# Attention kernel on eight cores: where three items' relative bias lies in SBUF, and when it is loaded

**Trace summary.** One profiled execution on the slowest core, in us unless ns is written; L12 is line 12 of the kernel. 1 busy time (PEld: TensorE's weight loads), 2 busy tenths in 40 slices (PEclk: granted clock), 3 DMA queues, 4 the chain that ended last, 5 costly groups with the idle time before them and its releaser, 6 DMA issues.

```text
span 1079.5 us, 15326 instructions; the slowest of 8 cores (1074.1 to 1079.5 us)
## 1 busy us (share of the span) xinstructions
PE 1064.0 (99%) x6040; PEld 892.1 (83%) x6040; DVE 670.5 (62%) x991; ACT 389.1 (36%) x607; POOL 260.6 (24%) x199
## 2 busy tenths in 40 slices
PE   8999999999999999999999999999999999999998
PEld 6688787888888888888888888778877679999998
DVE  5798537576675766687777777846774863232213
ACT  5643333433434243341344447422234454200002
POOL 0013232322324232005143345312131860000000
PEclk9999999999999999999999999999999899999999
DMA  9112321443354154895366542214666455888883
GB/s 261 65 40 78 117 78 56 159 137 113 104 174 135 44 174 137 277 316 167 103 209 213 155 163 83 81 59 125 201 204 181 143 151 175 268 282 286 272 274 122
DMA packets 70399, 172.14 MB, mean 159 GB/s; under 512 B 6836, under 2 KB 26364, under 8 KB 67428
## 3 DMA queue, kind: packets, MB, share of 16 engines
q1 hardware_dynamic: 69280, 168.54, 48.1%
q10 hardware_dynamic: 1048, 2.62, 0.8%
HBM read 141.79 MB, written 30.47 MB: 160 GB/s over the span
## 4 chain that ended last, share of the span: by engine, by line
PE 92%; DMA 4%; DVE 1%; POOL 1%; SPq 1%; issue 0%; ACT 0%; DVEq 0%; ACTq 0%
PE psum L623 64%; PE psum L823 15%; DMA up_raw<-ffn_units 3%; PE psum L947 2%; DMA added_a<-rel_rows 2%; PE psum L888 2%; PE psum L643 1%; PE psum L902 1%; PE psum L918 1%; PE psum L836 1%; PE psum L953 1%; PE psum L1008 1%; PE psum L795 1%; DVE up_lo L568 0%; SPq L2300 0%
## 5 line engine op out<-in xcount | busy, mean ns | idle before, releaser
L623 PE MATMUL psum<-h,up_hi 128*128 128x512 f32 x616 | 190.5, 389 | 1.5 <-DVE up_lo L1511 1.4
L623 PE MATMUL psum<-h,gate_hi 128*128 128x512 f32 x560 | 172.7, 390 | 1.2 <-DVE silu_gate L1637 1.2
L623 PE MATMUL psum<-operand,unit_hi 128*128 128x512 f32 x448 | 138.4, 390 | 0.3 <-DVE x L1740 0.3
L623 PEld LDWEIGHTS psum<-h,up_hi 128*128 128x128 f32 x616 | 115.5, 188 | 26.8 <-issue 2.3
L623 PEld LDWEIGHTS psum<-h,gate_hi 128*128 128x128 f32 x560 | 105.0, 188 | 23.8 <-DVE silu_gate L1637 2.0
L1740 DVE SCALAR_TENSOR_TENSOR x<-psum,x 128x512 f32<-128x512 f32 x144 | 97.6, 687 | 36.3 <-PE psum L623 25.7
L623 PE MATMUL psum<-h,up_lo 128*128 128x512 f32 x304 | 118.3, 389 | 0.0
L623 PE MATMUL psum<-h,gate_lo 128*128 128x512 f32 x280 | 108.9, 389 | 0.0
L623 PEld LDWEIGHTS psum<-operand,unit_hi 128*128 128x128 f32 x448 | 83.7, 188 | 18.8 <-issue 1.1
L623 PE MATMUL psum<-operand,unit_lo 128*128 128x512 f32 x224 | 87.2, 389 | 0.0
L823 PE MATMUL psum<-h_own,plain 128*128 128x136 f32 x608 | 75.3, 279 | 0.0
(11 more groups left out here) (283 smaller groups left out, 2113.0 us busy)
## 6 DMA issues: line engine op xcount, KB each, us to landing
plain<-plain_units SPq DMA_DIRECT2D x64, 512.0 KB, 5.2
w_raw<-plain_units SPq DMA_DIRECT2D x29, 512.0 KB, 4.9
operand<-hidden_parts SPq DMA_DIRECT2D x12, 1024.0 KB, 7.1
up_raw<-ffn_units SPq DMA_DIRECT2D x22, 512.0 KB, 4.6
gate_raw<-ffn_units SPq DMA_DIRECT2D x20, 512.0 KB, 4.7
hidden_differences<-t_rows SPq DMA_DIRECT2D x8, 1024.0 KB, 7.5
operand_raw<-hidden_differences SPq DMA_DIRECT2D x16, 512.0 KB, 5.7
unit_raw<-ffn_units SPq DMA_DIRECT2D x64, 128.0 KB, 4.0
```

The source lines that it names most:

```text
L623: mm = pe.matmul(out, w, m, start=first and n == 0, stop=last and n == 2, skip_group_check=onto)
```

**Old kernel.**

| | us |
|---|---|
| time before, median of 3 (lowest, highest) | 1083.38 (1082.03, 1086.94) |
| the profiled execution's own time | 1081.26 |
| its span, slowest core (cores 1074.1 to 1079.5) | 1079.5 |
| TensorE matmul busy | 1064.0 (99%) |
| VectorE busy | 670.5 (62%) |
| ScalarE busy | 389.1 (36%) |
| GpSimd busy | 260.6 (24%) |
| of the chain that ended last: TensorE, DMA | 92%, 4% |

**Reference program.**

```python
def band_sink_attention(q, k, v, bias, valid, sink):
    scale = HEAD_DIM ** -0.5
    s = jnp.einsum('bnqkgd,bnskd->bnkgqs', q, k).astype(jnp.float32) * scale + bias
    s = jnp.where(valid[None, :, None, None], s, NEG)
    ...
    m = jnp.maximum(s.max(axis=-1, keepdims=True), sk)
    p = jnp.exp(s - m)
    w = p / (p.sum(axis=-1, keepdims=True) + jnp.exp(sk - m))
    return jnp.einsum('bnkgqs,bnskd->bnqkgd', w.astype(v.dtype), v)
```

**Patch.** The biases of items 4, 5 and 7 get places of their own in the area that `h_hi` held; item 6 keeps the ring's place of item 2. Their six DMAs are issued by ScalarE once the last key product is done on TensorE, ahead of the squares of that product's head norm. The two DMAs of item 6 are issued after the exponentials of item 0, where those of item 4 were. Items 4, 5 and 7 count on the semaphores of items 1, 2 and 3. GpSimd's first mask of branch B, which writes over the places of items 4 and 5, waits for item 5's scores to be read.

```diff
--- before.py
+++ after.py
@@ -145,6 +145,7 @@
 
 LATE_ROUNDS, LATE_SPLIT, LATE_FROM = 3, 4, 4
 A_RING = 4
+BIAS_SIGNAL = [0, 1, 2, 3, 1, 2, 0, 3]
 NORM_PIECES = [(r, 0, None) for r in range(N_ROUNDS - LATE_ROUNDS)]
 FIRST_LATE = len(NORM_PIECES)
 for r in range(N_ROUNDS - LATE_ROUNDS, N_ROUNDS):
@@ -379,7 +380,11 @@
         probs, nxt = tensor("probs", [ROWS, 2, 2, TOK], nxt)
         probs_t, nxt = tensor("probs_t", [P, 4, 4, ROWS], nxt)
         mask_b_t, nxt = tensor("mask_b_t", [ROWS, 2, TOK], nxt)
-        kept, nxt = tensor("kept", [P, N_KEPT, OWN], nxt)
+        kept_at = nxt
+        kept, nxt = tensor("kept", [P, N_KEPT, OWN], kept_at)
+        later_bias = {4: h_hi_at, 5: h_hi_at + 4 * 2 * WIN, 7: kept_at + 4 * 13 * OWN}
+        for item, at in later_bias.items():
+            later_bias[item], _ = tensor(f"added_a_{item}", [ROWS, 2, WIN], at)
         o_t, nxt = tensor("o_t", [P, 2 * PAIRS, OWN], nxt)
         assert nxt <= w_at, (nxt, w_at)
 
@@ -603,6 +608,9 @@
             tile, i = QUARTERS[n]
             return tensor3[:, tile, CW * i:CW * (i + 1)]
 
+        def bias_of(i, h):
+            return later_bias[i][:, h, :] if i in later_bias else added_a[:, i % 6, h, :]
+
         def head_width(r):
             kind = JOBS[ROUNDS[r]][0]
             return {"kb": CW, "ka": WIN}.get(kind, OWN)
@@ -1355,6 +1363,11 @@
                 for j in range(len(JOBS)):
                     for r in rounds_amid(j):
                         head_roots(r)
+                    if j == LAST_KEYS:
+                        act.wait_ge(psum_full, JOB_EVENT[j] + 1)
+                        for i in (4, 5, 7):
+                            act.wait_ge(added_a_in[BIAS_SIGNAL[i]], 32)
+                            load_bias(i)
                     if j in ROUNDS:
                         head_square(ROUNDS.index(j))
                     for r in rounds_after(j):
@@ -1388,7 +1401,7 @@
                 for h in range(2):
                     first = (2 * pair + h) * ROWS * REL - OWN_W - ROWS * part - REL0
                     src = bass.AP(tensor=rows_dram.tensor, offset=first, ap=[[REL - 1, ROWS], [1, WIN]])
-                    act.dma_start(added_a[:, i % A_RING, h, :], src).then_inc(added_a_in[i % A_RING], 16)
+                    act.dma_start(bias_of(i, h), src).then_inc(added_a_in[BIAS_SIGNAL[i]], 16)
 
             def load_f_keys(p):
                 if p >= 2:
@@ -1397,8 +1410,8 @@
                 act.dma_start(f_keys[:, p % 2, :, :], src).then_inc(f_keys_in[p % 2], 16)
 
             def loads_beside(i):
-                if i + A_RING < FIRST_B:
-                    load_bias(i + A_RING)
+                if i == 0:
+                    load_bias(6)
                 if i == 6:
                     load_f_keys(1)
                 p = (i - FIRST_B - 1) // 2 + 2
@@ -1954,7 +1967,7 @@
                     dve.wait_ge(added_done, 2 * i + h + 1)
                     if branch == "a":
                         out, got = probs[:, i % 2, h, 0:WIN], psum[0:ROWS, 2 * h, 0:WIN]
-                        more, start = added_a[:, i % A_RING, h, :], neg_sink[0:ROWS, pair, h:h + 1]
+                        more, start = bias_of(i, h), neg_sink[0:ROWS, pair, h:h + 1]
                     else:
                         out, got = probs[:, i % 2, h, :], psum[0:ROWS, 2 * h:2 * h + 2, :].rearrange("p a n -> p (a n)")
                         more, start = added[:, i % 2, h, :], -NEG
@@ -2101,12 +2114,13 @@
                         if branch == "a":
                             if i == 0:
                                 pool.wait_ge(mask_a_in, 32)
-                            pool.wait_ge(added_a_in[i % A_RING], 32 * (i // A_RING + 1))
-                            out = added_a[:, i % A_RING, h, :]
+                            pool.wait_ge(added_a_in[BIAS_SIGNAL[i]], 32 * (i // A_RING + 1))
+                            out = bias_of(i, h)
                             pool.tensor_tensor(out, out, mask_a_t[part][:], ALU.add).then_inc(added_done, 1)
                         else:
                             if i == FIRST_B:
                                 pool.wait_ge(mask_b_in, 16)
+                                pool.wait_ge(score_read, 2 * (5 + 1))
                             pool.wait_ge(f_keys_in[pair % 2], 16 * (pair // 2 + 1))
                             if i >= FIRST_B + 2:
                                 pool.wait_ge(score_read, 2 * (i - 1))
@@ -2318,7 +2332,7 @@
 
                     first = (2 * pair + h) * ROWS * REL - OWN_W - ROWS * part - REL0
                     src = bass.AP(tensor=rows_dram.tensor, offset=first, ap=[[REL - 1, ROWS], [1, WIN]])
-                    sp.dma_start(added_a[:, i % A_RING, h, :], src).then_inc(added_a_in[i % A_RING], 16)
+                    sp.dma_start(bias_of(i, h), src).then_inc(added_a_in[BIAS_SIGNAL[i]], 16)
 
             def beside_job(j):
                 if j == 1:
```

**Predicted.** The prediction took TensorE to bound the kernel except where late biases stalled items 5 to 7. Saving 8.2 us there, less 1.3 for the later square and 1.3 of waiting, gave net 5.6 us: 1077.8 us, range 1075.0 to 1082.0.

**After the run.** About level: a run takes 0.2% more time than it did.

The changed kernel took 1083.58 us against 1081.59 us for the kernel before (22 runs each, on several occasions; the first three runs of before had a median of 1083.38 us). The ratio is 1.002, with a 95% interval of 1.001 to 1.0029. Medians are over all runs; the ratios leave out runs in which the cores of one die or both ran over 1% longer at a lower clock, as some runs of every kernel here did. The forecast was 1077.8 us, with a range of 1075.0 to 1082.0 us.

What follows compares the result with a forecast made beforehand.

Steps and rivals of the forecast that it cites:

- what bounded attention: In attention, TensorE was taken as the bound except from 826.3 to 848.0 us, where late biases held items 5 to 7.
- 8.2 us: Items 5 to 7 in attention: 13.5 us instead of 21.7 if all biases come in time, idle time and lowered clock included.
- nothing later would give a gain back: Behind attention TensorE stays the bound, so none of the gain is given back there; no loss was counted.
- net gain: Whole kernel: 5.6 us saved, after the later square and the remaining bias wait are taken off.
- 1.3 us for a later square: Ahead of the first gate product: six ScalarE issues make the last square start at about 804.5 us instead of 803.20.
- 1.3 us of waiting: In attention: about 1.3 us of bias waiting stays, with the queue sharing engines with the weight stream and item 6 last.
- the price of the six issues: On ScalarE ahead of the last square: two issues took 0.66 us, so six were taken to need 2.0 us.
- adverse case: Early loads crowd the queue, item 6 lands near 836 us, TensorE's clock drops before the first gate product: about 1086 us.
- item 6 behind item 7: In the bias queue: item 6 issued at 807.8 us instead of 816 but last, with about 1.3 us of waiting expected.

**Why the prediction was wrong.**

**Main cause.** Six DMA issues stand on ScalarE ahead of the square of the last keys, which the first gate product and all of attention behind it wait for. They held ScalarE for 5.8 to 7.6 us in seven cores (3.2 us in the eighth), and TensorE, idle meanwhile, then ran at half clock. With the same six loads issued at the same event by SyncE, the kernel took 1074.66 us against 1080.86 us, ratio 0.9948, instead of losing 0.2%. Item 8, the first of branch B, then started 8.4 us earlier than in the changed kernel by the median over the cores, and the time was 8.9 us lower. So issuing the loads from ScalarE at this place makes the difference between a gain of 0.5% and a loss of 0.2%. The new places of the biases are not the cause: they stayed where they were in that run.

**Right: what bounded attention.** The forecast said that the three items 5 to 7 stalled on late bias loads, 8.2 us in the slowest core with the lowered clock counted in, and that nothing later would give a gain back. In the slowest core of the kernel before, item 5's bias landed 16.9 us after its issue and item 6's 20.7 us. In the changed kernel the stretch from item 1's scores to item 8's fell from 39.4 to 32.8 us. With the six loads issued by SyncE, TensorE was busy for 32.97 us of the 33.00 us from the first gate product to item 8 in the slowest core. In that run item 8 began 37.2 to 38.7 us after the last key product in every core, against 41.9 to 45.7 us before. The median over the cores fell by 5.2 us (43.5 to 38.3), and the ratio stands for 5.6 us. The 8.2 us were read from the slowest core only. Four other cores had lost 3 to 4 us less there, so the gain is smaller than that. The forecast's net gain was 5.6 us as well, but that is chance: it was 8.2 us less 1.3 us for a later square and 1.3 us of waiting, neither of which this run has.

**Wrong: the price of the six issues.** The forecast took two issues at 0.66 us and scaled them to 2.0 us for six, which would put the square 1.3 us later. Measured in the slowest core of the changed kernel: 6.17 us for six, from 0.26 us for the first to 2.29 us for the last, and a square 5.5 us later, counted from the end of the key product. The pair that the price came from stood in another place: alone on its queue, beside a running exponential, though with the DMA engines 89% busy. Holding back four weight loads, three of them issued within 4 us ahead of the row and one beside its first, cut the six to 2.4 to 3.2 us, so loads of the other queue issued just before lengthen such a row. Even with the DMA engines 5% busy, six in a row took 3.19 us in one core, so scaling from a pair is wrong by itself too.

The Trainium skill, DMA: Bandwidth & Descriptors, section Issuing engines are not separate DMA queues, says that issuing from several engines "will only save the time on the sequencer it takes to initiate the DMA, which is usually small relative to the DMA itself". The run with SyncE's issues agrees on what is saved: the square was back at 0.7 to 0.9 us after the key product. It was not small here, 6.17 us for six loads of 104 KB. Perfetto Trace Analysis of the Trainium skill, section DMA Instruction — HWDGE, says that the profiled time of a DMA instruction is the sequencer's own, from its met semaphores over the making of descriptors to its freedom for the next instruction. The trace of the changed kernel agrees: the square starts at 809.65 us, 0.1 us after the sixth issue ends.

**Wrong: the clock was left out of the sum.** The forecast named a lowered clock ahead of the first gate product only in its adverse case, together with a late bias of item 6, and put it at nothing in its sum. In fact TensorE, idle for 4.73 us, got half its clock next: the sums of squares took 2.08 us instead of 1.12, and the first gate product 4.00 us instead of 2.12. That is 2.8 us more. With the square 5.5 us later, and 0.7 us less of scores between the square and its sums, the first gate product ended 7.6 us later than before, and item 1's scores, still slow at 1.57 us instead of 0.88, added 0.7 us. Against this 8.3 us the items after gained back 7.3 us, and item 8 began 1.0 us later than in the slowest core of before (46.7 instead of 45.7 us after the key product). By the median over the cores it is 3.3 us later (46.73 instead of 43.47), since cores with a smaller stall before had less to gain. The measured 0.2% is 2.2 us, between the two.

The Trainium skill, TensorE: Matmul & The Clock Gate, Part 1, gives two states of the clock gate, 1.2 GHz when idle and 2.4 GHz when busy. The trace of the changed kernel agrees: the window from 810.3 to 817.1 us, right behind the idle time, has a granted clock of 0.50, and that of the run with SyncE's issues has 1.00 at the same step.

**Not what happened: item 6 behind item 7.** The forecast expected 1.3 us of waiting for the bias of item 6, which stands last in the queue, and its adverse case had it land near 836 us. In the slowest core of the changed kernel the chain of waits has no bias DMA between 795 and 855 us. The adverse case named the right direction, the longer gap and the clock, but made the loss rest on a late wait that in fact went away as planned.

**Open.** What within the weight stream lengthens an issue was not isolated, nor what the number of issues in a row does by itself. In the changed kernel core 2 issued its six in 3.20 us while the DMA engines moved 354 GB/s at a share of 0.98, and core 1 needed 6.17 us at 277 GB/s and a share of 1.00, so the engines' busy share alone does not tell it. In core 2 the weight units ahead had been issued 2.5 us or more earlier, in core 1 1.7 us; one more was issued beside the first bias load in both. That is two cores, and no run tests it.

**What to carry to other kernels.**

A DMA issue is work of the engine that issues it. Before issues are put ahead of an instruction on the critical path, price them from a row of the same place (that many in a row, with that traffic around), not from a pair issued elsewhere, and give them to a queue whose engine has nothing to do next. If TensorE idles for some microseconds because of it, add what the following matmuls lose at half clock: here 2.8 us on top of the 5.5 us by which the square came later.

**What the runs showed of the hardware that was not expected.**

- Issues of one size on one queue took between 0.25 and 3.24 us each. In a row of six right behind 512 KB loads of another queue the last was the longest in all eight cores: 0.26, 0.35, 0.56, 0.43, 0.91 and 3.24 us in core 0. On SyncE's queue six took 2.7 to 5.1 us.
- With the DMA engines 5% busy, an issue in a row of six took 0.53 us on average, against 0.33 us in a pair that was issued with them 89% busy. The busy share of the DMA engines does not tell what an issue costs.
- After 4.73 us without work TensorE ran at 0.50 for the next 6.8 us. With the weights held back, squares started 2.4 to 3.5 us after the key product. The first gate product took 2.12 us in the core whose square came first, and 3.78 to 4.00 us in the other seven.
